# Four block sums of the first gate/up round moved from VectorE to accumulating transfers on GpSimd's queue

## The diff under test

S1 (both halves) and round 0's two sums of form 6 are no longer made by VectorE. GpSimd's queue issues an accumulating transfer for each: 128 x 1024 elements (512 KB) for a half of S1, as soon as the S3 of that half is made, and 128 x 2048 (1024 KB) for a half of form 6's sum, once b21 has been loaded, the transfer of form 3's sum has landed and form 2's units are split. Semaphores `s1_in` and `t4_in` tell of their landing; ACT's x_form_hi(1, j), ACT's split of form 6's units and SP's load of the next b12 wait on these. The count of `g_sum` is two lower for the later rounds, and `x_sum` counts six sums, not eight. No queue is reordered otherwise.

```
-        S3_0, S1_0, S2_0, S3_1, S1_1, S4_0, S2_1, S4_1 = range(1, 9)
+        S3_0, S2_0, S3_1, S4_0, S2_1, S4_1 = range(1, 7)
...
-            return 8 * b - 2 if b else 0
+            return 8 * b - 4 if b else 0
...
+                                    if b:
+                                        sp_.wait_ge(g_sum, sums_before(b) + 7 + v // 2)
+                                    else:
+                                        sp_.wait_ge(t4_in[v // 2], 16)
...
+            def add_b21_to_t2(half):
+                s1, s2, _ = slots(0)
+                pool.wait_ge(*loaded(0, "b21", half))
+                pool.wait_ge(t3_in[half], 16)
+                pool.wait_ge(u_lo, unit_no(0, 2, 2 * half + 1) + 1)
+                nc.gpsimd.dma_start(w_slot[s2][half][:, :, :], w_slot[s1][half][:, :, :],
+                                    accum_op=ALU.add).then_inc(t4_in[half], 16)
+
+            def add_a22_to_a21(j):
+                pool.wait_ge(x_sum, (S3_0, S3_1)[j])
+                nc.gpsimd.dma_start(x_raw(1, j), x_raw(6, j), accum_op=ALU.add).then_inc(s1_in[j], 16)
+
+            for j in range(2):
+                add_a22_to_a21(j)
             for half in range(2):
                 add_t2_to_b11(half)
+            for half in range(2):
+                add_b21_to_t2(half)
...
-                    act.wait_ge(x_sum, SUMS_DONE[f_, j])
+                    act.wait_ge(*((s1_in[j], 16) if f_ == 1 else (x_sum, SUMS_DONE[f_, j])))
...
-                    if b == 0 and f_ == 3:
-                        act.wait_ge(t3_in[v // 2], 16)
+                    if b == 0 and f_ != 2:
+                        act.wait_ge({3: t3_in, 6: t4_in}[f_][v // 2], 16)
...
-                elif which in (S1_0, S1_1):
-                    dve.wait_ge(x_sum, which - 1)
-                    last = nc.vector.tensor_tensor(a21, a21, a22, ALU.add)
...
-            x_sum_of(S1_0)
...
-            x_sum_of(S1_1)
...
-            weight_sum(0, 6, 0)
             first_units(5, 3, 4)
-            weight_sum(0, 6, 1)
```

More of the change, by code:

```diff
@@ L330, in build @@
         t3_in = [sem(f"t3_in{i}") for i in range(2)]
+        t4_in = [sem(f"t4_in{i}") for i in range(2)]
+        s1_in = [sem(f"s1_in{i}") for i in range(2)]
         ukv_hi = sem("ukv_hi")
@@ L583, in x_raw @@
             return {1: x_a21, 2: x_s2, 3: x_s3, 4: x_a12, 6: x_a22}[f_][:, 4 * j:4 * j + 4, :]
-        S3_0, S1_0, S2_0, S3_1, S1_1, S4_0, S2_1, S4_1 = range(1, 9)
-        SUMS_DONE = {(1, 0): S1_0, (1, 1): S1_1, (2, 0): S2_0, (2, 1): S2_1, (3, 0): S3_0, (3, 1): S3_1,
+        S3_0, S2_0, S3_1, S4_0, S2_1, S4_1 = range(1, 7)
+        SUMS_DONE = {(2, 0): S2_0, (2, 1): S2_1, (3, 0): S3_0, (3, 1): S3_1,
                      (4, 0): S4_0, (4, 1): S4_1}
@@ L912, in _ @@
                                 if f_ == (5 if b else 6):
-                                    sp_.wait_ge(g_sum, sums_before(b) + (7 if b else 5) + v // 2)
+                                    if b:
+                                        sp_.wait_ge(g_sum, sums_before(b) + 7 + v // 2)
+                                    else:
+                                        sp_.wait_ge(t4_in[v // 2], 16)
                                     load(b + 1, "b12", v // 2)
@@ L1386, in split_unit_hi @@
                 elif f_ in (2, 3, 6):
-                    if b == 0 and f_ == 3:
-                        act.wait_ge(t3_in[v // 2], 16)
+                    if b == 0 and f_ != 2:
+                        act.wait_ge({3: t3_in, 6: t4_in}[f_][v // 2], 16)
                     else:
-                        act.wait_ge(g_sum, sums_before(b) + {2: 2, 3: 4, 6: 6 if b else 4}[f_] + v // 2 + 1)
+                        act.wait_ge(g_sum, sums_before(b) + {2: 2, 3: 4, 6: 6}[f_] + v // 2 + 1)
                 else:
@@ L1975, in x_sum_of @@
             def x_sum_of(which):
-                j = {S3_0: 0, S1_0: 0, S2_0: 0, S4_0: 0}.get(which, 1)
+                j = {S3_0: 0, S2_0: 0, S4_0: 0}.get(which, 1)
                 a11, a12, a21, a22 = a11_raw(j), x_raw(4, j), x_raw(1, j), x_raw(6, j)
@@ L2032, in weight_sum @@
                     dve.wait_ge(*loaded(b, "b21", half))
[L2033 to L2036, removed]
+                    dve.wait_ge(g_sum, sums_before(b) + half + 5)
                     dve.wait_ge(u_lo, unit_no(b, 2, 2 * half + 1) + 1)
-                    nc.vector.tensor_tensor(s2, s1, s2, ALU.subtract if b else ALU.add).then_inc(g_sum, 1)
+                    nc.vector.tensor_tensor(s2, s1, s2, ALU.subtract).then_inc(g_sum, 1)
             mix_lo(1)
```

## What the kernel has to compute

```
h = rms_norm(x, g_ffn_pre)                       # 512 x 2048
ff = (silu(h @ w_gate) * (h @ w_up)) @ w_down    # w_gate, w_up: 2048 x 5632
x = x + rms_norm(ff, g_ffn_post)
```

## Where the time went without the edit

| | us |
|---|---|
| median of 3 runs | 1891.27 (1890.86 to 1894.36) |
| the profiled execution | 1893.49 |
| its span, first to last instruction | 1891.6 |
| PE busy in the span | 1866.3 (99%) |
| DVE busy | 1514.9 (80%) |
| ACT busy | 927.6 (49%) |
| POOL busy | 51.4 (3%) |

### One profiled run, no edit

The page is one execution under the profiler, slowest core; times in us unless marked ns, Lnnn a source line. Parts: engine busy times, 40 slices in busy tenths (PEclk is TensorE's granted clock), DMA queues, the critical chain, the costliest instruction groups (busy, mean ns, idle before and its releaser), DMA issues.

```text
span 1891.6 us, 22134 instructions
## 1 busy us (share of the span) xinstructions
PE 1866.3 (99%) x8682; PEld 1550.2 (82%) x8682; DVE 1514.9 (80%) x1652; ACT 927.6 (49%) x1228; POOL 51.4 (3%) x57
## 2 busy tenths in 40 slices
PE   9999999999999999999999999999999999999998
PEld 7888888888887788888888888888888788888886
DVE  4747657774558988898988989888898988888888
ACT  5446645564565645455455554545545743333332
POOL 0112201000000000000000000000000000000000
PEclk9999999999999999999999999999999999999999
DMA  7533222237674537346263462633626865646563
GB/s 208 167 84 82 63 78 90 79 135 280 230 242 160 145 100 234 107 149 206 78 229 120 137 215 76 221 122 134 222 85 229 332 239 206 239 159 255 213 226 130
DMA packets 207780, 317.18 MB, mean 168 GB/s; under 512 B 11043, under 2 KB 144764, under 8 KB 201532
## 3 DMA queue, kind: packets, MB, share of 16 engines
q1 hardware_dynamic: 203712, 305.69, 47.3%
q10 hardware_dynamic: 3036, 6.66, 1.1%
q0 software_dynamic: 928, 3.41, 0.8%
HBM read 262.49 MB, written 52.98 MB: 167 GB/s over the span
## 4 chain that ended last, share of the span: by engine, by line
PE 60%; DVE 4%; issue 1%; DMA 1%; ACT 1%; DVEq 0%; ACTq 0%
PE pair L2766 13%; PE pair L2768 13%; PE pair L2767 13%; PE pair L2815 6%; PE pair L2816 6%; PE pair L2817 6%; PE pair L2777 1%; DVE unit_lo L2009 1%; PE pair L2835 1%; PE pair L2834 1%; PE pair L2836 1%; DMA w_b<-in_w_down 1%; DMA h_forms<-h_stage 1%; DVE ring_lo L2258 0%; ACT unit_hi L1393 0%
## 5 line engine op out<-in xcount | busy, mean ns | idle before, releaser
L2766 PE MATMUL pair<-unit_hi,xf_hi 128*128 128x512 f32 x1224 | 481.6, 393 | 6.5 <-DVE unit_lo L2009 6.5
L2768 PE MATMUL pair<-unit_hi,xf_lo 128*128 128x512 f32 x1224 | 477.2, 390 | 0.0
L2767 PE MATMUL pair<-unit_lo,xf_hi 128*128 128x512 f32 x1224 | 476.7, 389 | 0.0
L2766 PEld LDWEIGHTS pair<-unit_hi,xf_hi 128*128 128x128 f32 x1224 | 229.9, 188 | 55.4 <-issue 5.8
L2768 PEld LDWEIGHTS pair<-unit_hi,xf_lo 128*128 128x128 f32 x1224 | 229.8, 188 | 48.5
L2767 PEld LDWEIGHTS pair<-unit_lo,xf_hi 128*128 128x128 f32 x1224 | 230.0, 188 | 46.3
L2815 PE MATMUL pair<-ring_hi,hfs 128*128 128x512 f32 x480 | 187.5, 391 | 1.5 <-ACT ht L1417 0.8
L2816 PE MATMUL pair<-ring_lo,hfs 128*128 128x512 f32 x480 | 186.9, 389 | 0.0
L2817 PE MATMUL pair<-ring_hi,hfs 128*128 128x512 f32 x480 | 186.9, 389 | 0.0
L491 DVE TENSOR_TENSOR wlo<-raw,whi 128x2048 fp32r<-128x2048 f32 (+2 forms) x46 | 97.1, 2117 | 81.1 <-ACT whi L484 81.1
L484 ACT ACTIVATE whi<-raw 128x2048 fp32r<-128x2048 f32 (+3 forms) x59 | 104.8, 1782 | 112.4 <-PE pair L771 79.0
(11 more groups left out here) (400 smaller groups left out, 3435.4 us busy)
## 6 DMA issues: line engine op xcount, KB each, us to landing
w_b<-in_w_down SPq DMA_DIRECT2D x40, 1024.0 KB, 5.0
h_forms<-h_stage SPq DMA_DIRECT2D x71, 512.0 KB, 5.0
raw<-in_w_o SPq DMA_DIRECT2D x32, 1024.0 KB, 5.0
hfs<-h_forms SPq DMA_DIRECT2D x30, 1024.0 KB, 8.4
raw<-in_w_in SPq DMA_DIRECT2D x16, 1024.0 KB, 5.8
w1a<-in_w_gate SPq DMA_DIRECT2D x16, 512.0 KB, 3.7
w1a<-in_w_up SPq DMA_DIRECT2D x16, 512.0 KB, 5.3
w1b<-in_w_gate SPq DMA_DIRECT2D x16, 512.0 KB, 3.8
```

What stands on the lines that cost most here:

```text
L2766: nc.tensor.matmul(dst, a[0], w[0], start=(at, k) == (0, 0), stop=False)
L2767: nc.tensor.matmul(dst, a[0], w[1], start=False, stop=False)
L2768: last = nc.tensor.matmul(dst, a[1], w[0], start=False, stop=(at, k) == (3, 1))
```

## Timing with the edit

Run time stayed within half a per cent, up by 0.45%.

The changed kernel takes 1900.77 us (median of 5 runs, 1900.34 to 1901.04); the kernel before took 1892.56 us beside it (5 runs). The ratio is 1.0045, 95% interval 1.0034 to 1.0055: slower by 8.2 us, where +5.6 was forecast. The profiled executions' spans are 1891.6 and 1899.1 us, +7.5.

What follows compares the result with a forecast made beforehand. PE bound the kernel, busy 1866.3 of 1891.6 us, with DVE pacing units 10 to 12. S1's latencies of 10.57 us less 2.51 gave 8.1, less form 6's 2.5: +5.6 us, 1896.9; range 1892.8 to 1901.5.

Steps and rivals of the forecast that it cites:

- the two (r + T): Latencies of S1's two transfers, added up because the second waits behind the first: 10.57 us in all.
- r: Time from a DVE sum's end to GpSimd's issue of S1's transfer: 1.17 us for the first, 0.60 for the second.
- T: Time from issue to landing of a 512 KB S1 transfer: 4.4 us for both, an estimate.
- the late case: Rival: loads stretch S1's first transfer, form 6's run late, or PE's clock falls; above +8.5 us, as +10.0; chance 0.20.
- Form 6: DVE drops two sums of 2.28 us, so PE's waits at units 23 and 24 go: a gain of 2.5 us.
- Quick transfers: Rival: S1's half-size transfers land in at most 3.5 us, leaving 0 to +3.8 us; chance 0.15.
- DVE's relief: Rival: S1's landings come within 1.6 us of issue, so the change gains, as -0.8 us, 1890.5; chance 0.05.
- The clock: PE idles 4.5 us between units 8 and 9, its clock may fall: at most 1.7 us, part of the late case.

Runs made afterwards that it cites:

- the load moved: The changed kernel, with SP issuing the load of b22's first half only after S1's first transfer has landed: 1898.58 us against 1892.11 for the kernel before.

## Review

### Why the prediction was right

**The direction and the mechanism** were right: S1's transfers stand at the head of two in-order queues, the second transfer waits for what is behind the first, and the latencies add. The table above closes within 0.1 us in four kernels.

**The size was partly luck.** By its own condition the forecast held while the two (r + T) were 8.8 to 13.5 us. They were 13.8, so the trace lies in the late case, to which I gave 0.20, just past its start. The time, +8.2, lies 0.3 us inside the forecast's band of +3.8 to +8.5, which is far less than the interval can tell (+6.4 to +10.4). The wide range, up to +10.2, took in both.

**Form 6: right.** Forecast 2.5, measured 2.9 (1889.2 against 1892.11; in the trace 2.7, of which 0.4 came back), and both PE waits went. But the cover was thinner than I wrote. I had priced the first half alone. The second half's load ran beside the first half's transfer and landed only just before POOL's issue at 660.71, and the second transfer then took 8.4 us. Transfers issued from 640 to 670 us after:

```profile
w2a<-w0a POOLq DMA_DIRECT2D x1, 1024.0 KB, 8.2
w2b<-w0b POOLq DMA_DIRECT2D x1, 1024.0 KB, 8.4
...
w0b<-in_w_up SPq DMA_DIRECT2D x1, 512.0 KB, 9.8
```

A load like the one that lands in 4.6 us took 9.8. ACT waited 4.5 us for this landing, and PE did not wait only because it was still busy with units 23 to 25 and the transposes behind them.

**S1: the term T of the first transfer was mis-sized.** I took 4.4 us for both, from the line between the 64 KB and the 1024 KB rows, and named the full DMA stretch as a possible stretch, without pricing it in. With no load beside it a transfer measured 5.1 (the load moved), and the second ones 4.6 to 4.9, so the line was 0.2 to 0.7 low. The first measured 7.7, because it was issued into b22's load: 3.3 us more than I took, where the whole forecast missed by 2.6. ACT's wait for it was 7.9 us, where I had named some 5. The r were 0.89 and 0.32 where I took 1.17 and 0.60, which gave 0.6 back. The sum that I put at 10.57 was 13.8.

**The Trainium skill's figure**, page "DMA: Bandwidth & Descriptors" (section "Anatomy of one DMA"), gives 3.2 us for 512 KB, an estimate. The measured 5.1 with no load beside it, and 7.7 with one, stand against it; its result of +3.2 us was the farther of the two. The same page of the Trainium skill (section "Rules for kernel authors") says to issue a transfer early, compute, and wait for its semaphore late. The runs agree: the kernel gains 4.9 us with the waits for S1 moved back, and loses 8.2 with them in front.

**The rivals.** Quick transfers and DVE's relief did not occur at S1: no landing came under 4.6 us. The late case holds for its cause: a load in flight did stretch the first transfer, to 7.7 us.

**The clock** did fall, and cost nothing that the sum would show. In the view by stretches after (granted clock in the third column from the right; the kernel's order of columns as in the earlier trace rows):

```profile
606.00:608.00 2.00, 0.00 (x0) 0.00 (x0) 2.00 (x1) 2.00 (x7) 0.00 (x0) 1.00 0.00 0
608.00:610.00 2.00, 0.54 (x1) 0.50 (x2) 2.00 (x3) 1.53 (x3) 0.00 (x0) 0.50 0.00 0
...
612.00:614.00 2.00, 2.00 (x6) 1.52 (x6) 0.72 (x1) 0.00 (x0) 0.80 (x1) 0.50 1.15 374
...
616.00:618.00 2.00, 1.66 (x8) 1.05 (x6) 0.04 (x1) 1.13 (x2) 0.00 (x0) 1.00 0.04 6
...
622.00:624.00 2.00, 2.00 (x6) 1.55 (x5) 2.00 (x3) 1.93 (x3) 0.76 (x1) 0.50 0.00 0
```

PE had idled 4.91 us before 609.46; the clock went to 0.50, that is 1.2 GHz, and unit 7's matmuls run at six in 2 us: the unit took 5.26 us (609.46 to 614.72), where one takes 2.72 at 1.00. That is why PE's waits grew by only 4.7 us, from 6.5 to 11.2, while PE fell behind by 8.6; the rest passed in the slow matmuls of units 7 and 9. A second fall came after the idle time before unit 9. Both slow units end in the shade of a wait: unit 9 waits for its low part in any case, and unit 10's low part, which ends at 623.75 + 1.22 = 624.97, comes after unit 9 even so:

```profile
623.75 1.22 DVE L2027 TENSOR_TENSOR unit_lo<-w_early,unit_hi 128x1024 fp32r<-128x1024 f32 x1
```

The table closes without a term for the clock. I had put the longest idle time before unit 9; it came before unit 7, because the first transfer was the longer one, and unit 7 at the lower clock then shortened the idle time before unit 9. With the load moved, where the first transfer took 5.1 us, the idle times are 2.24 us before unit 7 and 3.36 before unit 9.

### What to carry to other kernels

A sum moved from a busy engine to a transfer trades 1.2 us of work for 5 to 8 us of latency, and the trade is judged at the consumer: list what stands behind the waiting instruction on every in-order queue, and add the latencies where one wait leads to the next. Then move the wait, not the sum: here the same four transfers lost 8.2 us in the old order and gained 4.9 in one that does other work first. S1's transfers are the smaller part of that gain: in the traces they make 1.25 us of it, the new order with S1 on VectorE 1.9, and form 6 2.1 to 2.7. And price the transfer beside what is in flight when it is issued, not alone.

### What the runs showed of the hardware

An accumulating transfer within SBUF and a load from memory slow each other down. 512 KB accumulated took 5.1 us beside only the last of the stores of x, 4.6 to 4.9 when issued some 2 us before a load had landed, and 7.7 and 8.0 beside those stores and b22's load, which was in flight for 5.4 and 5.5 us of it. 1024 KB took 7.0 and 7.6 us alone, 8.2 and 8.4 with loads in flight. A 512 KB load that lands in 4.6 us alone took 9.8 beside form 6's first transfer. GpSimd's answer to a VectorE end was 0.89 us after a pause of 225 us and 0.32 after one of 15.
